# Interleaving the forget-gate prefix and the first projection with the gate matmuls, and a wider PSUM rotation in the output stage

## What was changed

- The forget-gate work is cut into three functions: projection and log-sigmoid (`stage_c1`) ahead of the gate groups, the prefix sum (`stage_c2`) after gate group 0, the split into three bf16 parts (`stage_c3`) after group 1.
- The generator of the first projection is made after gate group 5 and advanced once after each step of groups 6 and 7; what is left of it runs after them.
- In the output stage the transposes rotate through four PSUM tiles of their own (two `ST`, the two `OA`), and the matmuls through four others (the two `PJ`, two `ST`), where all took turns in the two `PJ`.

The removed lines of the forget-gate work, the same as those of the three functions, are left out of the diff.

```diff
@@ -627,6 +627,40 @@
                                      AP(PJ[pk], 0, [[512, 128], [128, 2], [1, 128]])),
                              reads=[r_PJ[pk]], writes=[r_MVp])
 
+            def stage_c1():
+                pk = nxt("pj", 2)
+                for tt in range(NT):
+                    for c in range(NCH):
+                        emit(PE, MM(PJ[pk][:, tt * 12:(tt + 1) * 12], hT_ap(c, tt * 128, 128), wfl[:, c * 12:(c + 1) * 12],
+                                    start=(c == 0), stop=(c == NCH - 1)),
+                             reads=[r_const, r_hT[tt // 4]], writes=[r_PJ[pk]])
+                emit(DVE, TT(fl, PJ[pk][:, 0:192], bfor[:], ALU.add), reads=[r_PJ[pk], r_const], writes=[r_sc] + r_tA)
+                emit(ACT, ACTV(Lg, fl, AF.Exp, scale=-1.0), reads=[r_sc], writes=[r_sc])
+                emit(ACT, ACTV(Lg, Lg, AF.Ln, bias=oneb[:, 0:1], scale=1.0), reads=[r_sc, r_zer], writes=[r_sc])
+
+            def stage_c2():
+                pk1 = nxt("pj", 2)
+                emit(PE, MM(PJ[pk1][:, 0:192], negtri, Lg), reads=[r_sc, r_const], writes=[r_PJ[pk1]])
+                pk2 = nxt("pj", 2)
+                emit(PE, MM(PJ[pk2][:, 0:192], negones, Lg), reads=[r_sc, r_const], writes=[r_PJ[pk2]])
+                emit(DVE, CP(tsb, PJ[pk2][:, 0:192]), reads=[r_PJ[pk2]], writes=[r_sc])
+                emit(DVE, MS(pre[:, 0:12], 0.0), writes=[r_sc])
+                for tt in range(1, NT):
+                    emit(DVE, TT(pre[:, tt * 12:(tt + 1) * 12], pre[:, (tt - 1) * 12:tt * 12], tsb[:, (tt - 1) * 12:tt * 12], ALU.add),
+                         reads=[r_sc], writes=[r_sc])
+                emit(DVE, TT(ctm, PJ[pk1][:, 0:192], pre, ALU.add), reads=[r_PJ[pk1], r_sc], writes=[r_sc])
+
+            def stage_c3():
+                p3 = lambda t, k: AP(t, k, [[576, 128], [3, 192]])
+                emit(DVE, TS(p3(P3, 0), ctm, 8.0, ALU.mult), reads=[r_sc], writes=[r_P3])
+                emit(DVE, STT(fl, ctm, 8.0, p3(P3, 0), ALU.mult, ALU.subtract), reads=[r_sc, r_P3], writes=[r_sc])
+                emit(DVE, CP(p3(P3, 1), fl), reads=[r_sc], writes=[r_P3])
+                emit(DVE, TT(Lg, fl, p3(P3, 1), ALU.subtract), reads=[r_sc, r_P3], writes=[r_sc])
+                emit(DVE, CP(p3(P3, 2), Lg), reads=[r_sc], writes=[r_P3])
+
+
+            stage_c1()
+            gen0 = None
             for g8 in range(8):
                 wk = load_weights(wg8_d.ap()[g8], 2048)
                 for t2 in range(NT // 2):
@@ -641,35 +675,16 @@
                                    AP(PJ[pk], 0, [[512, 128], [256, 2], [1, 256]]), AF.Silu),
                          reads=[r_PJ[pk]],
                          writes=[r_G[2 * t2][2 * g8], r_G[2 * t2][2 * g8 + 1], r_G[2 * t2 + 1][2 * g8], r_G[2 * t2 + 1][2 * g8 + 1]])
-
...
-
-            gen = proj_pair(0, 0)
-            for _ in gen:
+                    if gen0 is not None:
+                        next(gen0, None)
+                if g8 == 0:
+                    stage_c2()
+                elif g8 == 1:
+                    stage_c3()
+                elif g8 == 5:
+                    gen0 = proj_pair(0, 0)
+
+            for _ in gen0:
                 pass
             MQ = [Qa[0], Qb[0], Ka[0], Kb[0]]
             r_MQ = [r_Qa[0], r_Qb[0], r_Ka[0], r_Kb[0]]
@@ -732,16 +747,23 @@
             yTb = [yT, Qa[1]]
             r_yTb = [r_yT, r_Qa[1]]
 
+            FT = [STp[0].bitcast(BF16), STp[1].bitcast(BF16), OA[0].bitcast(BF16), OA[1].bitcast(BF16)]
+            r_FT = [r_ST[0], r_ST[1], r_OA[0], r_OA[1]]
+            FM = [PJ[0], PJ[1], STp[2], STp[3]]
+            r_FM = [r_PJ[0], r_PJ[1], r_ST[2], r_ST[3]]
+            fcnt = dict(t=0, m=0)
+
             def f_transposes(tt):
                 yk = tt % 2
                 for h8 in range(2):
-                    tk = nxt("pj", 2)
+                    tk = fcnt["t"] % 4
+                    fcnt["t"] += 1
                     for q in range(8):
                         c = h8 * 8 + q
-                        emit(PE, TP(PJb[tk][:, q * 128:(q + 1) * 128], G[:, tt * 2048 + c * 128:tt * 2048 + (c + 1) * 128], ident),
-                             reads=[r_G[tt][c], r_const], writes=[r_PJ[tk]])
-                    emit(DVE, CP(yTb[yk][:, h8 * 1024:(h8 + 1) * 1024], PJb[tk][:, 0:1024]),
-                         reads=[r_PJ[tk]], writes=[r_yTb[yk]])
+                        emit(PE, TP(FT[tk][:, q * 128:(q + 1) * 128], G[:, tt * 2048 + c * 128:tt * 2048 + (c + 1) * 128], ident),
+                             reads=[r_G[tt][c], r_const], writes=[r_FT[tk]])
+                    emit(DVE, CP(yTb[yk][:, h8 * 1024:(h8 + 1) * 1024], FT[tk][:, 0:1024]),
+                         reads=[r_FT[tk]], writes=[r_yTb[yk]])
 
             f_transposes(0)
             for tt in range(NT):
@@ -752,17 +774,18 @@
                     f_transposes(tt + 1)
                 pks = []
                 for half in range(2):
-                    pk = nxt("pj", 2)
+                    pk = fcnt["m"] % 4
+                    fcnt["m"] += 1
                     pks.append(pk)
                     for c in range(16):
-                        emit(PE, MM(PJ[pk][:], yTb[yk][:, c * 128:(c + 1) * 128],
+                        emit(PE, MM(FM[pk][:], yTb[yk][:, c * 128:(c + 1) * 128],
                                     big[:, c * 1024 + half * 512:c * 1024 + (half + 1) * 512],
                                     start=(c == 0), stop=(c == 15)),
-                             reads=[r_yTb[yk], r_wout] + r_hT, writes=[r_PJ[pk]])
+                             reads=[r_yTb[yk], r_wout] + r_hT, writes=[r_FM[pk]])
                 for half in range(2):
                     pk = pks[half]
-                    emit(DVE, TT(xt[k][:, half * 512:(half + 1) * 512], PJ[pk][:], xt[k][:, half * 512:(half + 1) * 512], ALU.add),
-                         reads=[r_PJ[pk], r_xt[k]], writes=[r_xt[k]])
+                    emit(DVE, TT(xt[k][:, half * 512:(half + 1) * 512], FM[pk][:], xt[k][:, half * 512:(half + 1) * 512], ALU.add),
+                         reads=[r_FM[pk], r_xt[k]], writes=[r_xt[k]])
                 rms_stats(xt[k][:], k, r_xt[k])
                 emit(DVE, STT(xs[k][:], xt[k][:], st[k][:, 2:3], gf[:], ALU.mult, ALU.mult),
                      reads=[r_xt[k], r_st[k], r_const], writes=[r_xs[k]])
```

## What the kernel has to compute

```python
h = rmsnorm(x, norm_g)                       # x: (16, 2048, 1024) float32
proj = h @ w_in
(fq, fk, fv, fg, flog, dq, dk, dv, dg, mq, mg) = split(proj)
logf = log_sigmoid(flog + b_forget)          # 12 columns
fox  = forgetting_attention(fq, fk, fv, logf)     # causal, bias c[q] - c[k], c = cumsum(logf)
dil  = dilated_attention(rope(dq), rope(dk), dv)  # three dilated windows, merged
mk, mv = split(rmsnorm(mem, mem_norm_g) @ w_mem_kv)
memo = memory_attention(mq, mk, mv)          # 4 heads over 256 memory tokens
y = concat(fox * silu(fg), dil * silu(dg), memo * silu(mg))   # 2048 columns
out = rmsnorm(x + y @ w_out, final_norm_g)
```

## The kernel as it stood

| what | number |
|---|---|
| time, median of 3 runs (lowest to highest) | 2997.63 us (2997.56 to 2999.02) |
| the profiled execution: its time, its span | 2997.63 us, 2995.9 us |
| TensorE matmul busy | 2227.8 us (74%) |
| VectorE, ScalarE busy | 1223.8 us (41%), 1251.5 us (42%) |
| PE's share of the chain of work that ended last | 58% |
| granted TensorE clock, mean of the slowest core | 0.876 |
| from issue to landing: x tile, gate weights, pair weights, w_out quarter | 4.0, 5.5, 7.1, 17.7 us |

### Its profile

How to read it: one execution, slowest core, us unless ns; L and a number is a source line. 1 busy time by engine, 2 the same in 40 slices (tenths; PEclk the granted TensorE clock), 3 DMA queues, 4 the chain that set the end, 5 groups by cost and what they waited for, 6 DMA issues and landing times.

```text
span 2995.9 us, 54150 instructions; the slowest of 8 cores (2984.0 to 2995.9 us)
## 1 busy us (share of the span) xinstructions
PE 2227.8 (74%) x17274; PEld 1267.4 (42%) x17544; DVE 1223.8 (41%) x3072; ACT 1251.5 (42%) x2665; POOL 283.8 (9%) x263
## 2 busy tenths in 40 slices
PE   3898899876766678656757979898767666685776
PEld 2684555433333334323336845554333333343332
DVE  6104444435455546322242044444354555553322
ACT  3232666544445446301132326665534555463111
POOL 0000000022212120000000000000222221200000
PEclk9998999988888879578867989999988989895888
DMA  5320100011101110032243210100110111120122
GB/s 153 64 50 12 23 12 12 8 33 40 31 24 33 33 36 2 1 85 83 72 148 85 40 22 12 23 12 1 40 40 22 33 33 33 36 52 6 56 85 78
DMA packets 37377, 124.50 MB, mean 42 GB/s; under 512 B 3824, under 2 KB 4080, under 8 KB 36080
## 3 DMA queue, kind: packets, MB, share of 16 engines
q0 software_dynamic: 8928, 42.59, 8.1%
q1 hardware_dynamic: 28176, 78.43, 8.0%
HBM read 146.83 MB, written 16.78 MB: 55 GB/s over the span
## 4 chain that ended last, share of the span: by engine, by line
PE 58%; DVE 13%; ACT 12%; issue 10%; DMA 4%; another core or an unknown queue 1%; ACTq 1%; DVEq 1%; SPq 0%; POOL 0%; POOLq 0%
PE p_PJ L127 36%; PE p_ST L127 10%; PE p_OA L127 9%; ACT s_PT L136 7%; DVE s_PT L141 3%; DVE s_G L149 3%; DMA s_xt<-x 3%; PE p_PJ L131 3%; ACT s_xs L137 2%; DVE s_xt L141 1%; DVE s_xs L141 1%; ACT s_st L136 1%; DMA s_big<-wout 1%; DVE s_rd L161 1%
## 5 line engine op out<-in xcount | busy, mean ns | idle before, releaser
L136 ACT ACTIVATE s_PT<-p_ST 128x512 bf16<-128x512 f32 (+3 forms) x2048 | 954.3, 526 | 985.8 <-PE p_ST L127 829.8
L127 PE MATMUL p_PJ<-s_big,s_wsl 128*128 128x512 bf16 x2502 | 660.0, 410 | 194.4 <-DVE s_xs L141 138.5
L127 PE MATMUL p_OA<-s_Vp,s_PT 128*128 128x65 bf16 x6528 | 529.5, 198 | 186.9 <-DVE s_PT L141 143.2
L127 PEld LDWEIGHTS p_OA<-s_Vp,s_PT 128*128 128x128 bf16 x6528 | 392.2, 101 | 513.4 <-issue 356.6
L141 DVE TENSOR_TENSOR s_PT<-s_PT,s_cbf 128x512 bf16<-128x512 bf16 x960 | 361.3, 394 | 474.6 <-ACT s_PT L136 454.9
L127 PEld LDWEIGHTS p_PJ<-s_big,s_wsl 128*128 128x128 bf16 x2560 | 254.2, 103 | 519.0 <-issue 302.4
L127 PE MATMUL p_ST<-s_Qa,s_Ka 128*128 128x512 bf16 (+3 forms) x908 | 306.5, 370 | 3.0 <-issue 1.1
L127 PE MATMUL p_ST<-s_Qb,s_Kb 128*128 128x512 bf16 (+3 forms) x886 | 304.2, 367 | 1.1
L137 ACT ACTIVATE s_xs<-s_xt 128x1024 f32<-128x1024 f32 x68 | 71.8, 1056 | 458.1 <-DVE s_xt L141 400.3
L127 PE MATMUL p_PJ<-s_wsl,s_big 128*128 128x256 bf16 x2048 | 225.5, 273 | 5.6 <-DMA s_wsl<-wg 4.9
L149 DVE SCALAR_TENSOR_TENSOR s_G<-p_OA,s_rd,s_G 128x64 bf16<-128x64 f32 (+1 forms) x896 | 204.2, 287 | 27.2 <-DVE s_rd L161 0.5
(11 more groups left out here) (105 smaller groups left out, 1913.0 us busy)
## 6 DMA issues: line engine op xcount, KB each, us to landing
s_xt<-x SPq DMA_DIRECT2D x64, 512.0 KB, 4.0
s_ropeb<-rope SPq DMA_DIRECT2D x48, 512.0 KB, 4.1
s_wsl<-wpair POOLq DMA_DIRECT2D x24, 768.0 KB, 7.1
out<-s_xs SPq DMA_DIRECT2D x32, 512.0 KB, 3.0
s_wsl<-wg POOLq DMA_DIRECT2D x16, 512.0 KB, 5.5
s_big<-wout POOLq DMA_DIRECT2D x8, 1024.0 KB, 17.7
s_wsl<-wmkv POOLq DMA_DIRECT2D x8, 512.0 KB, 6.6
s_xt<-mem SPq DMA_DIRECT2D x4, 512.0 KB, 3.6
```

Of the source, the lines that this page charges most:

```text
L127: return lambda t: t.matmul(out, lhsT=lhsT, rhs=rhs, start=start, stop=stop, skip_group_check=sgc)
L136: return lambda a: a.activation(out=out, in_=in_, func=func, bias=bias, scale=scale)
```

## On the chip

New time over old: 0.9708, so faster.

The kernel became 2.9% faster: the ratio of the timed runs is 0.9708, 95% interval 0.9691 to 0.9725, which on 2997.63 us is about 2910 us. The profiled execution took 2905.42 us (span 2903.8 us). The plain median of the 12 timed runs, 2918.25 us, includes five executions in which one die ran at a lower granted clock; the ratio leaves those out, and the other seven took 2903.94 to 2920.40 us.

What follows compares the result with a forecast made beforehand. The prediction took the output stage, where transposes and matmuls share two PSUM tiles, as the bound: 4.1 us less per tile, 14 tiles, two batches, 115 us; front end net 0. From 2997.6 us it forecast 2884 us, 2864 to 2912 us 8 times in 10.

Steps and rivals of the forecast that it cites:

- The output stage: Output stage: parting the PSUM tiles of transposes and matmuls cuts a tile from 13.73 to about 9.6 us, 115 us in all.
- the round of scaling, store, x load, additions and statistics: Output stage: the sequence left to pace each tile once the PSUM wait goes, 9.54 us as the last tile showed.
- near that or shorter: Output stage: TensorE's part of a tile against the 9.54 us round, 9.1 us of matmuls and some 1.3 us of transposes.
- Net per batch: 0, give or take 5 us: Front end: hidden waits and newly exposed weight transfers were claimed to cancel, 0 within 5 us per batch.
- The exposed weight transfers: Front end: pair weights' 7.1 us transfer exposed for 5 us; the last gate weights wait about 4 us more.
- the prediction's case of a slower kernel: x round trip already paces tiles near 13.7 us, weight stalls and clock drops cost 10 us per batch: 3015 us; slower: 0.03.
- The 3.00 us wait for ScalarE in the prefix: Front end, forget-gate prefix: TensorE's 3.00 us wait for ScalarE was claimed to go.
- its other wait, at the second gate group: Front end: the prefix still takes both PSUM tiles, so the 5.92 us stall moves to the second gate group.
- The gate matmuls of the first projection hide about 5 us of its PSUM waits: Front end: gate matmuls interleaved with the first projection were claimed to hide about 5 us of its PSUM waits.
- The direction: Whole kernel: faster by over 0.2% at 0.95, within 0.2% at 0.02, slower at 0.03.

## Looking back

### Why the prediction was right about the output stage and wrong about the front end

**The output stage: right, in mechanism and size.** The prediction read that a tile of 13.7 us held a long TensorE pause, because transposes and output matmuls took turns in the same two PSUM tiles, and that with tiles of their own a tile would fall to about 9.6 us, for 115 us over two batches. A tile now takes 9.64 us (median; 13.70 before), and the two output stages got 112 us shorter. This is the whole cause of the gain: with the output stage changed alone the kernel took 0.9636 of the time before, with the front end changed alone 1.0086. What counts is that the two uses are parted, not the depth: with two PSUM tiles for each a tile still took 9.63 us. That holds while the load of x paces the tile; whether two are enough once it does not was not run.

**What paces the stage now: right.** The 9.54 us between the last two scalings of batch 0, which the prediction took for the round of scaling, store, x load, additions and statistics, is about what every tile now takes. With the x load put ahead of the store a tile fell to 7.80 us, all of it TensorE's, and the kernel to 0.9498.

**The clock in the output stage: right, but not priced.** The prediction called TensorE's part of a tile "near that or shorter", with 9.1 us of matmuls and 1.3 us of transposes. These add up to 10.4 us, more than the 9.54 us of the round; they fit under it only because the matmuls got faster, which the prediction allowed for without a number. In the stretches compared the granted clock rose from 0.88 to 0.98, and 32 matmuls took 7.07 us.

**The front end: wrong.** "Net per batch: 0, give or take 5 us" is the step that failed. The front end, from the gates to the first projection, lost 12.5 us in each batch (168.3 to 180.9 us, 168.6 to 181.1 us), 25 us in all. That is about the distance between the 2884 us forecast and the 2910 us measured. The time in it without a matmul rose by 9 us a batch (18.7 to 28.0 and 19.2 to 28.1 us, mean of the cores), and the matmul time by 3.5 us for the same instructions. Three terms make up the loss: about 4 us of hiding that did not happen, 5.4 us of waits for a copy, and 3.5 us of slower matmuls, the last two put at nothing in the sum of the prediction. Term by term:

- The exposed weight transfers, forecast at 5 and about 4 us, were 5.5 and 3.8 us on the slowest core: right. But the sum left out what stands behind such a wait; the clock drops are named only in the prediction's case of a slower kernel, whose two batches at 10 us would give 3018 us and not the 3015 it states. After the wait for the pair weights eight matmuls took 3.57 us instead of 1.89 us, and after the one for the last gate weights sixteen gate matmuls and eight others took 3.57 and 3.17 us instead of 1.91 and 1.89 us. With the last two gate groups' weights loaded ahead into idle buffers, both waits and the slow matmuls went, 15.0 and 13.7 us a batch; that alone undoes the loss.
- The 3.00 us wait for ScalarE in the prefix was forecast to go: right, it is gone. The prefix was forecast to keep its other wait, at the second gate group: right, 5.5 us (5.92 us before).
- "The gate matmuls of the first projection hide about 5 us of its PSUM waits": wrong. Of such waits only 1.0 us, at the V transposes, stood where gates could fill it; the others (2.7 and 2.6 us) belong to the transposes of the forget bias, which still come after the last gate group, and stayed.
- A wait was missed altogether: four times 1.33 us a batch. Each advance of the generator was emitted after the SiLU of the gate step, and ScalarE works in that order, so the copy of finished V columns stood behind a SiLU that still waited for its matmuls, and the next projection step waited for the copy's PSUM tile. With the copy emitted first the front end got 5.3 and 6.6 us shorter.

**The direction: right.** Faster by 2.9%. What is not accounted for: the slowest core lies 10 us above the mean of the cores, before 6 us, and the parts outside these two stages are 9 us shorter, 6.6 us of it in batch 0's attention, whose code is the same. There the traces show a pattern without a cause: that stretch took 930 to 931 us in the two kernels with the old front end and 924 to 927 us in the six with the new one, while in batch 1 it ranges from 923 to 928 us without such an order. No run was made for either. Nor was one made with the earlier weights, the earlier copy and the earlier x load together.

### What to carry to other kernels

When transposes feeding a matmul share a small PSUM rotation with its outputs, give each kind tiles of its own: two of each were enough here, where another round paced the tile. Then look for the next round in the chain, above all a load that an in-order queue issues behind a store. Before work is moved into another stage, check three things at the new place: is its weight slot free a full transfer ahead, does any queue get its copies out of PSUM in the order in which they become ready, and what clock will TensorE have after the waits that are left.

### What the runs showed of the hardware

Waits of TensorE did not cost alike. In the kernel after, behind the waits of 5.54 us for the pair weights and 3.85 us for the last gate weights, its next matmuls took up to twice their time; behind the four waits of 1.33 us for the V copy they ran at full pace (1.89 us for eight). But the length of the one wait does not tell. In the output stage 32 matmuls took 7.07 us behind waits of up to 1.83 us and 8.75 us behind one of 2.22 us, but 7.07 us again behind later ones of 2.19 and 2.83 us. And in the front end shorter waits in a row were enough: of four of 1.24, 1.58, 1.50 and 1.38 us, sixteen transposes took 1.05 us behind each of the first three and 1.86 us behind the last (start us, busy us, work, idle before and its releaser):

```profile
280.32 1.05 PE L131 MATMUL p_PJ<-s_cbf,s_XQ 128*6 128x128 bf16 x16 [1.50 <-DVE s_XQ L153]
282.75 1.86 PE L131 MATMUL p_PJ<-s_cbf,s_XK 128*6 128x128 bf16 x16 [1.38 <-DVE s_XK L145]
```

The Trainium skill, "TensorE: Matmul & The Clock Gate", Part 1, says that the clock gate opens and closes by how busy the engine has recently been; the trace agrees, with a granted clock of 0.91 in the front end's last stretch (209 to 275 us) against 1.00 in gate groups without a wait (160 to 215 us, before).

With the load of x issued ahead of the store, all eight cores ran the output matmuls and transposes with hardly a pause at a granted clock of 1.00, busy for 77.47 to 78.00 us of a stretch of 78 us, each counted from its own core's start. One of them (busy us of PE, PEld, DVE, ACT, POOL, then clock, DMA share, GB/s):

```profile
1340.00:1418.00 78.00, 78.00 (x482) 40.25 (x481) 38.65 (x50) 16.46 (x40) 0.00 (x0) 1.00 0.39 135
```

The same page of the Trainium skill says that a limiter takes a die to 13/16 of the clock once three of its cores run dense matmuls. In this stretch of this execution no core was taken there: 32 matmuls of 512 columns took 6.91 us, 0.216 us each, at a granted clock of 1.00, the upper of the two levels (2.4 GHz).
